# Dealing the rows of the experts' weights to partitions in consecutive runs

## The diff under test

Row r of an expert's w1 or w3 (a row of the contraction, 2 KB) went to partition r mod 128, slot r div 128; it now goes to partition r div 8, slot r mod 8. For w2 (rows of 4 KB) it is r div 4 and r mod 4 in place of r mod 128 and r div 128. So that the other factor's turned columns meet the same rows, the normalised rows are written with column 8p+k at place 128k+p, by the last VectorE add of the norm, which now reads a separate buffer; the router's weights are loaded in the same order. SiLU on ScalarE and the product on VectorE write the activation with column 4p+k at place 128k+p, in strides of 512 B.

```diff
--- before.py
+++ after.py
@@ -1708,7 +1708,7 @@
         x = [c.sb(f"x_in{b}", [P, D]) for b in range(3)]
         x1 = [c.sb(f"x1_{b}", [P, D]) for b in range(2)]
         xn = [c.sb(f"xn2_{b}", [P, D]) for b in range(3)]
-        junk = c.sb("squares", [P, D])
+        junk, xs_ = c.sb("squares", [P, D]), c.sb("xn2_before_shift", [P, D])
         grow, arow, brow = c.sb("gate_row", [P, D]), c.sb("scale_row", [P, D]), c.sb("shift_row", [P, D])
         xT = c.sb("x2T", [P, KD, P])
         ssq = c.sb("ssq", [P, 2])
@@ -1749,7 +1749,7 @@
                 for t in range(2):
                     load_x(t)
                 for n, (name, c0, c1) in enumerate((("group", 0, NGR), ("expert", NGR, NR))):
-                    sp.dma_start(wR[:, :, c0:c1], A[f"w_router_{name}"][0].rearrange("(k p) n -> p k n", p=P)).then_inc(R_in, 16)
+                    sp.dma_start(wR[:, :, c0:c1], A[f"w_router_{name}"][0].rearrange("(p k) n -> p k n", k=KD)).then_inc(R_in, 16)
                     sp.dma_start(bR[:, c0:c1], A[f"b_router_{name}"].to_broadcast([P, c1 - c0])).then_inc(rb_in, 16)
                 load_x(2)
                 for s in range(NT + 1):
@@ -1920,9 +1920,10 @@
                     if t > 2:
                         v.wait_ge(xn_st[t % 3], 16 * (t // 3))
                         v.wait_ge(x_tp, 2 * t - 4)
-                    did(v.scalar_tensor_tensor(out=xn[t % 3][:, :], in0=x1[t % 2][:, :], scalar=st["rstd2"][:, 0:1], in1=arow[:, :],
+                    did(v.scalar_tensor_tensor(out=xs_[:, :], in0=x1[t % 2][:, :], scalar=st["rstd2"][:, 0:1], in1=arow[:, :],
                                                op0=ALU.mult, op1=ALU.mult), xs_d, t + 1)
-                    v.tensor_tensor(xn[t % 3][:, :], xn[t % 3][:, :], brow[:, :], ALU.add).then_inc(xn_d, 1)
+                    spread = [a.rearrange("t (p k) -> t p k", k=KD) for a in (xs_[:, :], brow[:, :])]
+                    v.tensor_tensor(xn[t % 3][:, :].rearrange("t (k p) -> t p k", k=KD), spread[0], spread[1], ALU.add).then_inc(xn_d, 1)
 
                 def logits(t):
                     if t == 0:
@@ -1986,12 +1987,12 @@
 
 
 def load_w13(sp, A, E, e, b, m):
-    src = A[("w1", "w3")[m]][0].rearrange("e (k p) n -> e p k n", p=P)[ds(e, 1)].rearrange("a p k n -> (a p) k n")
+    src = A[("w1", "w3")[m]][0].rearrange("e (p k) n -> e p k n", k=KD)[ds(e, 1)].rearrange("a p k n -> (a p) k n")
     sp.dma_start(E["lo13"][:, b, m, :, :].bitcast(F32), src).then_inc(E[("w1_in", "w3_in")[m]][b], 16)
 
 
 def load_w2(sp, A, E, e):
-    src = A["w2"][0].rearrange("e (k p) n -> e p k n", p=P)[ds(e, 1)].rearrange("a p k n -> (a p) k n")
+    src = A["w2"][0].rearrange("e (p k) n -> e p k n", k=KE)[ds(e, 1)].rearrange("a p k n -> (a p) k n")
     sp.dma_start(E["w2r"][:, :, :], src).then_inc(E["w2_in"], 16)
 
 
@@ -2406,7 +2407,8 @@
                     act.wait_ge(g_mm, n + 1)
                     if past(n, 1):
                         act.wait_ge(a_tp, n)
-                    nc.scalar.activation(ac[:, :], psG[:, :], ACT.Silu).then_inc(si_d, 1)
+                    nc.scalar.activation(ac[:, :].rearrange("t (k p) -> t p k", k=KE),
+                                         psG[:, :].rearrange("t (p k) -> t p k", k=KE), ACT.Silu).then_inc(si_d, 1)
                     rows_hi(n + 1)
                     if past(n, 1):
                         output(n - 1)
@@ -2449,7 +2451,8 @@
                     n_hi = entry(v, N_SPLIT, n, 1, PIECES * NE)
                     v.wait_ge(si_d, n + 1)
                     v.wait_ge(u_mm, n + 1)
-                    v.tensor_tensor(ac[:, :], ac[:, :], psU[:, :], ALU.mult).then_inc(ac_d, 1)
+                    spread = ac[:, :].rearrange("t (k p) -> t p k", k=KE)
+                    v.tensor_tensor(spread, spread, psU[:, :].rearrange("t (p k) -> t p k", k=KE), ALU.mult).then_inc(ac_d, 1)
                     rows_lo(n + 1)
                     with v.If(job > 0):
                         split_lo(v, E, other, n_hi + PIECES - 1)
```

## What the kernel has to compute

```python
D_MODEL, SEQ, N_EXPERTS, TOP_K, D_EXPERT = 1024, 2048, 32, 2, 512
...
def hierarchical_moe(h, w_rg, b_rg, w_re, b_re, w1, w3, w2):
    ...
    g_logits = (hf @ w_rg + b_rg).astype(jnp.float32)
    ...
    e_logits = (hf @ w_re + b_re).astype(jnp.float32).reshape(n_tok, N_EXPERT_GROUPS, EXPERTS_PER_GROUP)
    ...
    xb = hf[row_tok].reshape(n_blocks, MOE_BLOCK, d)

    def expert_block(args):
        xblk, e = args
        return (jax.nn.silu(xblk @ w1[e]) * (xblk @ w3[e])) @ w2[e]

    yb = lax.map(expert_block, (xb, block_expert)).reshape(cap, d)
    out = jnp.zeros((n_tok, d), jnp.float32).at[row_tok].add(yb.astype(jnp.float32) * row_w[:, None])
    return out.reshape(bsz, seq, d).astype(h.dtype)
...
        x = x + gt1 * rms_norm(y, g_post_mix[l])
        h = rms_norm(x, g_pre_ffn[l]) * (1.0 + sc2) + sh2
        y = hierarchical_moe(h, w_router_group[l], b_router_group[l], w_router_expert[l],
                             b_router_expert[l], w1[l], w3[l], w2[l])
        x = x + gt2 * rms_norm(y, g_post_ffn[l])
```

## Baseline

| | |
|---|---|
| time, median of 3 runs | 3350.86 us (3345.94 to 3356.57) |
| the profiled execution's own time | 3348.11 us |
| its span | 3346.3 us |
| mean granted TensorE clock | 0.903 |
| busy: PE, PEld, DVE, ACT, POOL | 85%, 66%, 52%, 37%, 11% |
| loads of w1 and w3 (`w_lo<-in_w_dram`), 64 of 2048 KB | 14.5 us from issue to landing, median |
| loads of w2 (`w_raw<-in_w_dram`), 32 of 2048 KB | 9.0 us, median |
| DMA packets, bytes | 239034, 582.27 MB |

### Profiler output for the unedited kernel

One profiled execution on the slowest core, in us unless ns is written; L12 is line 12 of the kernel. 1 busy time (PEld: TensorE's weight loads), 2 busy tenths in 40 slices (PEclk: granted clock), 3 DMA queues, 4 the chain that ended last, 5 costly groups with the idle time before them and its releaser, 6 DMA issues. The chain is left out here.

```text
span 3346.3 us, 43979 instructions
## 1 busy us (share of the span) xinstructions
PE 2852.3 (85%) x13938; PEld 2200.2 (66%) x13939; DVE 1748.0 (52%) x3553; ACT 1233.2 (37%) x2158; POOL 355.5 (11%) x477
## 2 busy tenths in 40 slices
PE   5788999999969899996998999598999999988930
PEld 2267787787858565554787887476777777766720
DVE  6753633425105464443775544656655655566746
ACT  0221012111102576654221332246454555455623
POOL 5501110111101000000000000100000100000024
PEclk9889999999989899955999999699999999988965
DMA  7763423212148431124454432558663657569768
GB/s 231 262 220 107 151 75 120 99 58 91 66 165 279 156 108 59 59 65 155 147 187 157 160 140 107 195 201 301 225 240 136 231 191 261 195 252 337 264 223 285
DMA packets 239034, 582.27 MB, mean 174 GB/s; under 512 B 39299, under 2 KB 74131, under 8 KB 232252
## 3 DMA queue, kind: packets, MB, share of 16 engines
q1 hardware_dynamic: 207932, 482.71, 41.3%
q0 software_dynamic: 19168, 65.43, 5.5%
q10 hardware_dynamic: 11808, 32.51, 2.4%
HBM read 446.98 MB, written 150.90 MB: 179 GB/s over the span
## 5 line engine op out<-in xcount | busy, mean ns | idle before, releaser
L857 PE MATMUL pso<-w_in_hi,h_hi 128*128 128x512 f32 x1024 | 410.9, 401 | 25.3 <-issue 12.2
L857 PE MATMUL pso<-w_in_lo,h_hi 128*128 128x512 f32 x1024 | 405.2, 396 | 0.0
L857 PE MATMUL pso<-w_in_hi,h_lo 128*128 128x512 f32 x1024 | 402.8, 393 | 0.0
L1984 DVE TENSOR_TENSOR w_lo<-w_lo,w_hi (+1 forms) x132 | 293.2, 2282 | 0.0
L1978 ACT ACTIVATE w_hi<-w_lo (+1 forms) x132 | 241.3, 1902 | 86.7 <-DMA w_lo<-in_w_dram 86.5
L857 PEld LDWEIGHTS pso<-w_in_hi,h_hi 128*128 128x128 f32 x1024 | 195.4, 191 | 68.6 <-issue 21.2
L2445 DVE TENSOR_TENSOR w_lo<-w_raw,w_hi 128x2048 fp32r<-128x2048 f32 x100 | 224.3, 2284 | 24.7 <-ACT w_hi L2403 24.5
L2359 PE MATMUL ps_g<-w_hi,xgT_hi 128*128 x400 | 179.8, 449 | 61.8 <-DVE w_lo L1984 51.6
L857 PEld LDWEIGHTS pso<-w_in_lo,h_hi 128*128 128x128 f32 x1024 | 194.9, 190 | 44.9
L857 PEld LDWEIGHTS pso<-w_in_hi,h_lo 128*128 128x128 f32 x1024 | 195.3, 191 | 42.1
L1183 ACT ACTIVATE probs<-probs,negmax 128x256 f32<-128x256 f32 (+1 forms) x384 | 173.2, 454 | 116.0 <-DVE negmax L1147 115.8
(11 more groups left out here) (390 smaller groups left out, 5450.0 us busy)
## 6 DMA issues: line engine op xcount, KB each, us to landing
w_lo<-in_w_dram SPq DMA_DIRECT2D x64, 2048.0 KB, 14.5
w_raw<-in_w_dram SPq DMA_DIRECT2D x32, 2048.0 KB, 9.0
s_yb<-yo ACTq DMA_DIRECT2D x50, 512.0 KB, 4.6
wmod<-in_w_mod_dram SPq DMA_DIRECT2D x48, 512.0 KB, 5.6
rec<-s_rec SPq DMA_DIRECT2D x32, 704.0 KB, 4.2
xt<-in_x_dram SPq DMA_DIRECT2D x32, 512.0 KB, 5.5
w_raw<-in_w_in_dram SPq DMA_DIRECT2D x32, 512.0 KB, 5.5
s_qkvu<-proj_st SPq DMA_DIRECT2D x16, 1024.0 KB, 4.7
```

Source lines behind the costliest of these rows:

```text
L857: mm = nc.tensor.matmul(pso[n][:, :], a[b][:, k, :], w[:, k, cols], start=k == 0 and m == 0, stop=k == KD - 1 and m == 2)
L1984: v.tensor_tensor(w13_piece(E["lo13"], side, j), w13_piece(E["lo13"], side, j).bitcast(F32), w13_piece(E["hi13"], side, j), ALU.subtract). ...
```

## On the chip

Change in run time: +0.2%.

The changed kernel takes 3356.06 us (median of 19 runs, 3349.69 to 3362.7), the kernel before 3348.49 us in its 19 runs beside them. The ratio is 1.002, with a 95% interval of 1.0013 to 1.0026: about 7 us slower. The profiled execution took 3350.57 us, with a span of 3348.8 us and a granted clock of 0.903, as before.

What follows compares the result with a forecast made beforehand. The prediction took TensorE to bound the mix stage and the expert stage, the latter with gaps made by the weights. Loads 22 us less, strided product 7 and mix stage 1 us more: 14 us less, 3337 us, range 3308 to 3362 us.

Steps and rivals of the forecast that it cites:

- The expert stage has gaps that the weights make, and a shorter landing shortens the path: Expert stage: TensorE-bound with gaps from weight loads (ScalarE waits 85.9 us in 18 pieces); shorter landing helps at about 18 experts.
- An expert's 6.3 MB gain from long runs, 22 us: Expert stage loads: 14.8 us in place of 17.5 us per expert; 1.2 us taken at each of 18 waits, 22 us less.
- The strided product costs 0.33 us at about 20 blocks, 7 us: Expert stage, VectorE's product with strided output: 1015 against 686 ns, on the path where TensorE waits for it; 7 us more.
- The mix stage hides its slower add: Mix stage: TensorE busy for all 160 us shown, so one slower VectorE add per tile should hide, except the last tile's.
- The 1 us forecast for the last tile: End of the mix stage: only the last tile's slower VectorE add can reach the end, about 1 us more.
- The way to the other side: Strongest counter-case: weight loads no faster and strided product dearer, about 3371 us; slower by over 0.3% had chance 0.19.
- no faster DMA: Counter-case, weight loads: 360 GB/s is set by reads and contention rather than short runs, so long runs bring nothing.
- a product that costs 0.8 us at 25 blocks: Counter-case, expert stage: the product, read and written with strides, costs 0.8 us at 25 blocks.

## Looking back

### Why the prediction was wrong

**The main cause.** The strided activation cost more than the faster loads brought. The forecast was 22 us gained by the loads, 7 us lost by the strided product and 1 us by the mix stage, 14 us less in all. With all weights in long runs and the activation in plain rows the kernel took 3335.68 us, against 3347.06 us before: 11 us gained. With SiLU and the product written in strides of 512 B as well it took 3356.06 us: 20 us lost.

The change is three things, and each was measured alone. w1 and w3 in runs of 16 KB instead of 2 KB, with the norm's strided add, make the kernel 0.53% faster (ratio 0.9947, 0.9934 to 0.996). w2 in runs of 16 KB instead of 4 KB makes it 0.32% slower (1.0032, 1.002 to 1.0043). SiLU and product written with a stride of 512 B make it 0.43% slower (1.0043, 1.0029 to 1.0057). In us of the kernel before, that is 18 gained, 11 lost and 14 lost. The product of the three is 0.9947 x 1.0032 x 1.0043 = 1.0022, and 1.002 (1.0013 to 1.0026) was measured for all together: 3356.06 us against 3348.49 us. The prices are not fixed, though. Added to the kernel that had w1 and w3 in long runs (3330.8 us), w2's long runs cost 5 us (the intervals of the two ratios, 0.9947 and 0.996, overlap) and then the strides 20 us.

**The expert stage has gaps that the weights make, and a shorter landing shortens the path: right.** With w1 and w3 alone in long runs their landing fell from 14.5 to 12.9 us and the kernel took 3330.8 us instead of 3347.06 us. ScalarE's wait for the loads shows only part of such a gain. It fell from 85.9 to 77.4 us there, 8.5 us for 16 us of time. It was 83.9 us where all weights came in long runs and the activation in plain rows, which gained 11 us, and with the strides alone it fell to 82.9 us though the kernel took 14 us longer. The loads, the splits and the matmuls form a loop, as the next load waits for the matmuls; when it turns faster, ScalarE comes to its wait sooner too. The period per expert, 23.30 to 22.19 us with w1 and w3 alone in long runs, shows the gain.

**An expert's 6.3 MB gain from long runs, 22 us: failed for w2, and about twice too large in all.** For w1 and w3 (4.2 MB, so 15 of the 22 us) the size was good, 16 to 18 us measured. The step counted w2, a third of the bytes, as gaining alike: it took 360 GB/s for all loads, a mean over the expert stage, and 425 for all after, the rate of a table load in runs of 16 KB. The trace of the kernel before could have told the two apart. In the first window below only a load of w2 is in flight beside stores and gathers, in the second only those of w1 and w3 (last columns DMA share and GB/s):

```profile
2658.00:2662.00 4.00, 3.37 (x17) 2.54 (x16) 2.33 (x4) 3.63 (x5) 0.00 (x0) 1.00 0.98 396
2670.00:2684.00 14.00, 14.00 (x66) 11.13 (x65) 7.15 (x7) 2.78 (x5) 2.32 (x3) 1.00 0.97 358
```

When full that is 404 GB/s for w2 in runs of 4 KB and 369 for w1 and w3 in runs of 2 KB, so w2 was near 425 already and had little to gain. With w2's runs alone lengthened the kernel took 3359.57 us, 11 us more by the ratio, and ScalarE's wait for w1 and w3 was 91.6 us instead of 85.9 us. In the changed kernel the rate in the expert stage rose from 198 GB/s at a busy share of 0.55 to 199 at 0.52, or 360 to 383 GB/s when full.

Why w2's long runs cost time is not fully settled. Its least landing in the experts was 7.8 us before and 8.3 us with them alone, its median 8.9 and 9.1 us; 16 KB is no better than 4 KB, though better than 2 KB for w1 and w3. Towards the end of the stage w2 is issued 1.2 to 1.6 us ahead of the next w1 on the same queue, and the mean landing of w1 and w3 in the experts grew from 14.4 to 14.8 us in that run. This fits a delay that is passed on from w2 to them, but no run changed the order of issue.

**The strided product costs 0.33 us at about 20 blocks, 7 us: a half to a third of what the strides cost.** The product went from 686 to 1062 ns, near the 0.33 us forecast. SiLU, which writes in the same strides, was not priced at all, and it went from 581 to 1080 ns. Both lie one behind the other on a chain that the forecast named for the product alone: ScalarE splits the weights that it waited for, then does SiLU, then VectorE does the product, and only then the low halves that TensorE waits for. In one block this chain grew from 9.63 to 10.41 us. If all 18 blocks where ScalarE had waited for a load grew by these 0.78 us, that makes 14 us, an estimate, and the strides alone measured 14 us (3360.63 us against 3347.06 us). In the changed kernel the same strides cost 20 us (3356.06 us against 3335.68 us), which this estimate doesn't reach. The rest stays open. With SiLU put back to plain rows and only the product strided the kernel took 3344.13 us, 12 us under the changed one, or 10 us by the ratios. So SiLU, for which no wait of TensorE is recorded, was about half of the cost.

**The mix stage hides its slower add: not contradicted.** The add went from 1225 to 2016 ns for each of 16 tiles, and TensorE stayed busy for all of the 160 us shown. The kernel with w1 and w3 alone in long runs contains this add and was the fastest. The 1 us forecast for the last tile is too small to be seen: the first gate matmul of the experts came at 2149.2 us of the span in the changed kernel and at 2149.7 us before, but at 2144.5 and 2155.3 us in two kernels whose code up to there is that of the kernel before.

**The way to the other side**, which the prediction priced at 3371 us, named two reasons: no faster DMA, and a product that costs 0.8 us at 25 blocks. DMA did get faster for w1 and w3, so the first was wrong. The second had the right size for the wrong reason: 0.8 us is what SiLU and the product cost together, and the product alone cost 0.38 us. The measured time, 3356.06 us, lies inside the range of 3308 to 3362 us; the direction was missed.

### What to carry to other kernels

Where a layout change has several parts, price each tensor by itself, from the rate of its own loads: here 2 KB runs (369 GB/s when full) were worth lengthening, 4 KB runs (404) were not, and the strided activation that w2's runs needed cost 14 to 20 us more. List every instruction that takes the new stride, and follow its engine's order onwards: it is on the path when anything behind it on the same engine, or behind its reader, is waited for. Ask which engine can take a stride in its shadow: with TensorE's turns reading the strided columns the kernel took 3336.77 us, with the writes strided 3356.06 us. Leaving w2 and the activation alone was better than both, 3330.8 us.

### What the runs showed of the hardware

A write in strides of 512 B made a 128x512 SiLU on ScalarE take 1080 ns instead of 581 ns, and the product on VectorE 1062 ns instead of 686 ns. It is the write that counts for the product: in place, reading and writing the strided tile, it took 1062 ns; reading plain rows and writing strided ones, 1072 ns. No run reads with strides and writes plain rows. The Trainium skill, "SBUF — State Buffer", in its section "Door 1: The DMA port swizzle", says that accesses which go to a new 16-byte line each time pay a penalty. The writes agree, 0.73 ns per element more on VectorE and 0.97 ns on ScalarE; VectorE's strided read showed none beside the strided write. TensorE's weight load of 128x128 float32 took 192 ns instead of 142 ns when its columns were 32 B apart, its matmul 278 instead of 275 ns.

Longer runs of w1 and w3 on SyncE's queue made the transfers of the other queues slower. In the stretch 2950 to 3170 us the stores of the output rows and the gathers of the input rows landed, first before, then after (median us to landing last):

```profile
w_lo<-in_w_dram SPq DMA_DIRECT2D x16, 2048.0 KB, 18.0
...
s_yb<-yo ACTq DMA_DIRECT2D x10, 512.0 KB, 7.2
...
xg<-s_xn,idx POOLq DMA_INDIRECT x9, 8.6
```

```profile
w_lo<-in_w_dram SPq DMA_DIRECT2D x16, 2048.0 KB, 16.7
...
s_yb<-yo ACTq DMA_DIRECT2D x10, 512.0 KB, 10.8
...
xg<-s_xn,idx POOLq DMA_INDIRECT x10, 12.2
```

With w1 and w3 alone in long runs the stores took 10.8 us and the gathers 10.8 us; with w2 alone in long runs 7.3 and 8.7 us, as before. So the stores' 3.6 us more come with the runs of w1 and w3, whose own median landing fell by 1.3 us here, and so do 2.2 of the gathers' 3.6 us. They cost nothing visible: between 2140 and 3200 us no engine's wait is put down to a store or a gather, before or after. The Trainium skill, "DMA: Bandwidth & Descriptors", section "Queues, rings and completion order", says that a DMA engine takes turns between its queues packet by packet. The rows are as one would expect by it when a load's packets grow: on SyncE's queue the profile's packets went from 2.4 KB (53.97 MB in 22192) to 13.6 KB (54.82 MB in 4020) on average, while those of the stores and gathers stayed. No run here shows the turns themselves.
